# First units by halves, prefix tails carried over, new sample taps and a later residual chain in a hybrid decoder layer

## The edit

It has four parts. (1) In the first stage, the norm of the first 256 tokens is followed at once by the first two units on these tokens alone, then come the second norm and two more such halves, and the other token halves later; the mean is taken over eight matmuls on unfolded squares in place of one more addition on VectorE; the load of L2's first tokens waits for the third load of weights. (2) The last transposes and state products of L1 and L2 are issued in the first three units of the next stage, and the norms of the next stage's tokens stand at other units. (3) For B's sampled tokens, ScalarE copies the history of 3 rows and the 8 new rows side by side into a tile, so that each of the three taps is one instruction on VectorE and not two, and it also makes the two copies of history that VectorE made. (4) In the up projection B's second norm, its squares and h2 come one unit later, and the additions of squares stand ahead of the residual's scaling in a unit.

```diff
@@ -406,13 +407,18 @@
...
+    NT = {"L1": ((3, 7), (8, 13)), "L2": ((1, 6), (7, 12))}
     def pe_norm(pe, g, p):
...
             pe.wait_ge(aq.h, aq.of("ln", "nrs", *norm_before(g, p)))
-        for k in range(4):
-            o = pe.matmul(ps[:, 4, 0:w], c2048[:, :], NQ(g, p)[:, 0, k, 0:w], start=(k == 0), stop=(k == 3))
+        n = 8 if g == "L1" else 4
+        for k in range(n):
+            if k == 4:
+                pe.wait_ge(aq.h, aq.of("nsq", g, p, 3))
+            o = pe.matmul(ps[:, 4, 0:w], c2048[:, :], NQ(g, p)[:, k // 4, k % 4, 0:w], start=(k == 0), stop=(k == n - 1))
         o.then_inc(sx.h, sx.ev("nmean", g, p))
@@ -483,6 +489,40 @@
...
+    def pe_xhalf(pe, u, half, W, second):
+        g = "L1"
+        c = ORD[g][u]
+        if not second:
+            r0 = pe_pair(pe, 512, False, de, "tap", g, c)
+        else:
+            r0 = region["tap", g, c]
+        c0 = 256 if second else 0
+        for k in range(16):
+            if second and k % 4 == 0:
+                pe.wait_ge(dq.h, dq.of("hTq", k // 4))
+            o = pe.matmul(psf[:, r0 + c0:r0 + c0 + 256], W[:, (half * 16 + k) * 128:(half * 16 + k + 1) * 128],
+                          H[g][:, k, c0:c0 + 256], start=(k == 0), stop=(k == 15))
+        if second:
+            o.then_inc(mm.h, mm.ev("x", g, c))
+    early = {}
+    def pe_first(pe):
+        pe_norm(pe, "L1", 0)
+        pe.wait_ge(dq.h, dq.of("hT", "L1", 0))
+        early[0] = pe_w(pe)
+        for u in range(2):
+            pe_xhalf(pe, u, u, early[0], False)
+        pe_norm(pe, "L1", 1)
+        early[1] = pe_w(pe)
+        for u in range(2):
+            pe_xhalf(pe, 2 + u, u, early[1], False)
+        for u in range(2):
+            pe_xhalf(pe, u, u, early[0], True)
+        wfree[0] = mm.n
     def pe_lite_T(pe, g, u):
@@ -515,26 +555,39 @@
...
+    BEHIND = {"L2": "L1", "A": "L2"}
     def pe_lite(pe, g):
...
         for u in range(20):
-            if u % 2 == 0:
-                W = pe_w(pe)
-            pe_xunit(pe, g, u, u % 2, W)
-            if u % 2 == 1:
-                pe_wdone()
+            if g == "L1" and u < 4:
+                if u >= 2:
+                    pe_xhalf(pe, u, u % 2, early[1], True)
+                if u == 3:
+                    wfree[1] = mm.n
+            else:
+                if u % 2 == 0:
+                    W = pe_w(pe)
+                pe_xunit(pe, g, u, u % 2, W)
+                if u % 2 == 1:
+                    pe_wdone()
+            if g in BEHIND and u < 3:
+                pe_lite_tail(pe, BEHIND[g], u)
             if u == 2:
                 pe_decay(pe, g)
-            if u in (7, 14):
-                pe_norm(pe, {"L1": "L2", "L2": "A"}[g], 0 if u == 7 else 1)
+            for p in range(2):
+                if u == NT[g][p][1]:
+                    pe_norm(pe, {"L1": "L2", "L2": "A"}[g], p)
             if u >= 2:
...
                 pe_lite_St(pe, g, u - 3)
-        for u in (18, 19):
-            pe_lite_T(pe, g, u)
-            pe_lite_St(pe, g, u - 1)
-        pe_lite_St(pe, g, 19)
+    def pe_lite_tail(pe, g, u):
+        if u < 2:
+            pe_lite_T(pe, g, 18 + u)
+        pe_lite_St(pe, g, 17 + u)
@@ -908,7 +963,7 @@
...
                     pe_chain_mean(pe, "B", "m")
-                if u == 13:
+                if u == 14:
                     pe_chain_mean(pe, "B", "x")
@@ -967,8 +1022,7 @@
...
             if st == "n1":
-                for p in range(2):
-                    pe_norm(pe, "L1", p)
+                pe_first(pe)
             elif st[0] == "L":
@@ -1112,6 +1166,19 @@
...
             o = a.activation(b[:, 1:npr], psf[:, r:r + npr - 1], AF.Identity, scale=scw[:, c, 2:3])
+        if s:
+            x3 = psf[:, r + npr:r + npr + 128].rearrange("p (j t) -> p j t", t=8)
+            hs = sconv[:, c, :].rearrange("p (j k) -> p j k", k=3)
+            h = xh[u % 2]
+            if u == 0:
+                a.wait_ge(aux_in.h, aux_in.of("sconv"))
+            if u >= 2:
+                a.wait_ge(de.h, de.of("tap", g, ORD[g][u - 2]))
+            a.copy(h[:, :, 3:11], x3)
+            a.copy(h[:, :, 0:3], hs).then_inc(aq.h, aq.ev())
+            a.copy(hist_s[:, c, :], psf[:, r + npr - 3:r + npr])
+            a.wait_ge(aq.h, aq.n)
+            o = a.copy(hs, x3[:, :, 5:8])
         o.then_inc(aq.h, aq.ev("tap0", g, c))
@@ -1161,27 +1228,28 @@
...
             act_tap0(a, g, u)
+            if g in BEHIND and u < 3:
+                act_Stl(a, BEHIND[g], 17 + u)
             if u == 0:
...
                 act_silu(a, g, u - 1)
-            if 1 <= u <= 4:
-                act_nsq(a, nxt, 0, u - 1)
-            if u == 8:
-                act_nrs(a, nxt, 0)
-            if u == 15:
-                act_nrs(a, nxt, 1)
-            if 8 <= u <= 11:
-                act_nsq(a, nxt, 1, u - 8)
+            for p in range(2):
+                q0, m = NT[g][p]
+                if u == m + 1:
+                    act_nrs(a, nxt, p)
+                if q0 <= u <= q0 + 3:
+                    act_nsq(a, nxt, p, u - q0)
         act_silu(a, g, 19)
-        for u in range(16, 20):
-            act_Stl(a, g, u)
+        act_Stl(a, g, 16)
...
             act_tap0(a, g, u)
+            if g in BEHIND and u < 3:
+                act_Stl(a, BEHIND[g], 17 + u)
             if u == 0:
@@ -1413,9 +1481,9 @@
...
                              ).then_inc(aq.h, aq.ev("fg", g, c))
-                if 4 <= u < 12:
-                    act_sqx(a, "B", 2 * (u - 4))
-                    act_sqx(a, "B", 2 * (u - 4) + 1)
+                if 5 <= u < 13:
+                    act_sqx(a, "B", 2 * (u - 5))
+                    act_sqx(a, "B", 2 * (u - 5) + 1)
                 u += 1
@@ -1519,8 +1588,12 @@
...
             o = v.scalar_tensor_tensor(H[g][:, k, c0:c0 + w], x_row(g, p, k), nmp[:, k:k + 1], nrs[:, 0:w], MUL, MUL)
+            if (g, p) == ("L1", 1) and k in (3, 7, 11):
+                o.then_inc(dq.h, dq.ev("hTq", k // 4))
         if k1 == 16:
             o.then_inc(dq.h, dq.ev("hT", g, p))
+            if (g, p) == ("L1", 1):
+                dq.at["hTq", 3] = dq.n
@@ -1564,20 +1637,13 @@
...
         a3 = ac[:, npr:npr + 128].rearrange("p (j t) -> p j t", t=8)
-        x3 = bk[:, lead + npr:lead + npr + 128].rearrange("p (j t) -> p j t", t=8)
-        hs = sconv[:, c, :].rearrange("p (j k) -> p j k", k=3)
-        if u == 0:
-            v.wait_ge(aux_in.h, aux_in.of("sconv"))
-        v.tensor_copy(hist_s[:, c, :], bk[:, lead + npr - 3:lead + npr])
         for d in (1, 2, 3):
...
                 v.wait_ge(dq.h, dq.n)
-            v.scalar_tensor_tensor(a3[:, :, d:8], x3[:, :, 0:8 - d], w(3 - d), a3[:, :, d:8], MUL, ADD
-                                   ).then_inc(dq.h, dq.ev())
-            v.scalar_tensor_tensor(a3[:, :, 0:d], hs[:, :, 3 - d:3], w(3 - d), a3[:, :, 0:d], MUL, ADD
-                                   ).then_inc(dq.h, dq.ev())
-        v.wait_ge(dq.h, dq.n)
-        v.tensor_copy(hs, x3[:, :, 5:8]).then_inc(de.h, de.ev("tap", g, c))
+            o = v.scalar_tensor_tensor(a3, xh[u % 2][:, :, 3 - d:11 - d], w(3 - d), a3, MUL, ADD)
+            if d < 3:
+                o.then_inc(dq.h, dq.ev())
+        o.then_inc(de.h, de.ev("tap", g, c))
@@ -1611,15 +1679,13 @@
...
                 dve_evT(v, g, u - 2)
-            if 3 <= u <= 5:
-                dve_nadd(v, nxt, 0, u - 2)
-            if 10 <= u <= 12:
-                dve_nadd(v, nxt, 1, u - 9)
-            for p, u0 in ((0, 8), (1, 15)):
+            for p in range(2):
+                q0, m = NT[g][p]
+                u0 = m + 1
+                if q0 + 1 <= u <= q0 + 3:
+                    dve_nadd(v, nxt, p, u - q0)
                 if u0 < u <= u0 + 4:
                     dve_nout(v, nxt, p, 4 * (u - u0) - 4, 4 * (u - u0))
-        dve_evT(v, g, 18)
-        dve_evT(v, g, 19)
@@ -2008,14 +2076,14 @@
...
                 taps(c, g, u, 1)
+                if 6 <= u < 14:
+                    dve_accx(v, "B", 2 * (u - 6))
+                    dve_accx(v, "B", 2 * (u - 6) + 1)
                 if 3 <= u < 11:
...
                     dve_xn(v, "B", 2 * (u - 3) + 1)
-                if 5 <= u < 13:
-                    dve_accx(v, "B", 2 * (u - 5))
-                    dve_accx(v, "B", 2 * (u - 5) + 1)
-                if 14 <= u < 18:
-                    for f in range(4 * (u - 14), 4 * (u - 13)):
+                if 15 <= u < 19:
+                    for f in range(4 * (u - 15), 4 * (u - 14)):
                         dve_h2B(v, f)
@@ -2100,13 +2168,12 @@
...
             if st == "n1":
-                for k in range(1, 4):
+                for k in range(1, 3):
                     dve_nadd(v, "L1", 0, k)
...
                 dve_nadd(v, "L1", 1, 2)
-                dve_nadd(v, "L1", 1, 3)
                 dve_nout(v, "L1", 1, 0, 16)
@@ -2169,6 +2236,10 @@
...
             pool_conv(pl, g, u)
+            if g == "L2" and u == 18:
+                pl.wait_ge(dq.h, dq.of("hT", "L2", 1))
```

(25 more changed lines are left out.)

## The computation

```python
h = rms_norm(x, p["norm_mix_pre"])
proj = h @ p["w_in"]
a_u, a_v, z, xbc, dt_raw = ...
xbc, new_conv = causal_depthwise_conv(xbc, conv_state, conv_w, conv_b)  # 4 taps
xbc = jax.nn.silu(xbc)
...
y, new_state = ssd_scan(x, dt, a, bm, cm, init_state)
...
x = x + rms_norm(mix, p["norm_mix_post"])
f, new_ffn_conv = conv_ffn(rms_norm(x, p["norm_ffn_pre"]), ffn_conv_state, ...)
x = x + rms_norm(f, p["norm_ffn_post"])
```

## Baseline

| what | value |
|---|---|
| time, median of 3 runs | 2560.83 us |
| time of the profiled execution | 2567.33 us |
| span of it, slowest core (cores: 2536.9 to 2565.8) | 2565.8 us |
| TensorE busy | 2301.0 us (90%) |
| VectorE, ScalarE, GpSimd busy | 54%, 33%, 26% |
| mean granted TensorE clock, slowest core | 0.960 |
| chain that ended last: PE / DVE / DMA / issue | 68% / 12% / 7% / 7% |
| first x units (L1) begin | 46.35 us |
| TensorE waits on sample taps in B's x stage, 796 to 916 us | 17.7 us in 17 waits |
| TensorE waits for the sum of squares at the second norm of B's chain | 12.0 us |

### One profiled run, no edit

The page is one execution under the profiler, slowest core; times in us unless marked ns, Lnnn a source line. Parts: engine busy times, 40 slices in busy tenths (PEclk is TensorE's granted clock), DMA queues, the critical chain, the costliest instruction groups (busy, mean ns, idle before and its releaser), DMA issues.

```text
span 2565.8 us, 44420 instructions; the slowest of 8 cores (2536.9 to 2565.8 us)
## 1 busy us (share of the span) xinstructions
PE 2301.0 (90%) x15805; PEld 1480.0 (58%) x15905; DVE 1374.5 (54%) x2851; ACT 854.0 (33%) x1494; POOL 678.9 (26%) x733
## 2 busy tenths in 40 slices
PE   3888899988998899976999988999999999999994
PEld 1467787556545565554667534555555676446762
DVE  3657433784335844873321487688888986000113
ACT  2656442542224533552121333233333333111110
POOL 0336531550002732541200140122221220110223
PEclk9999898998999999997999998999999999999997
DMA  9777696337996973349959888866655896987997
GB/s 207 118 152 115 102 151 112 59 47 133 181 166 124 188 143 66 67 83 180 179 99 183 164 162 143 180 156 157 156 140 132 170 192 119 179 152 130 166 181 165
DMA packets 82440, 365.73 MB, mean 143 GB/s; under 512 B 9264, under 2 KB 17712, under 8 KB 57648
## 3 DMA queue, kind: packets, MB, share of 16 engines
q0 software_dynamic: 43056, 266.49, 61.5%
q1 hardware_dynamic: 34560, 79.62, 11.4%
q10 hardware_dynamic: 4608, 16.78, 1.7%
HBM read 569.47 MB, written 43.07 MB: 239 GB/s over the span
## 4 chain that ended last, share of the span: by engine, by line
PE 68%; DVE 12%; DMA 7%; issue 7%; ACT 3%; POOL 1%; POOLq 1%; SPq 0%; DVEq 0%; ACTq 0%
PE psum L906 23%; PE psum L850 10%; PE psum L929 9%; PE psum L481 7%; PE psum L564 5%; PE psum L788 4%; PE psum L611 3%; DMA t_wslot<-w_down 2%; DMA t_x1r<-x_A 1%; DVE t_caccb L1562 1%; DMA t_wv<-wsTs 1%; DMA t_xst<-xl 1%; DMA x_B<-t_mo 1%; DVE t_accw L1914 1%; DMA t_sjb<-sstT 1%
## 5 line engine op out<-in xcount | busy, mean ns | idle before, releaser
L906 PE MATMUL psum<-t_h,t_wslot 128*128 128x512 bf16 (+2 forms) x4209 | 701.4, 327 | 10.9 <-DVE t_fa L1976 9.2
L906 PEld LDWEIGHTS psum<-t_h,t_wslot 128*128 128x128 bf16 x4224 | 411.3, 97 | 300.9 <-issue 20.7
L929 PE MATMUL psum<-t_actT,t_wslot 128*128 128x321 bf16 (+1 forms) x1936 | 323.2, 328 | 10.7 <-DMA t_wslot<-w_down 9.0
L1408 ACT ACTIVATE t_fa<-psum,t_cpk 128x510 f32<-128x510 f32 (+2 forms) x264 | 175.7, 671 | 431.5 <-PE psum L906 324.6
L929 PEld LDWEIGHTS psum<-t_actT,t_wslot 128*128 128x128 bf16 x1936 | 187.8, 97 | 146.4 <-issue 15.3
L850 PE MATMUL psum<-t_mix,t_wslot 128*128 128x321 bf16 (+1 forms) x1525 | 257.2, 331 | 5.7 <-ACT t_accw L1357 3.1
L850 PEld LDWEIGHTS psum<-t_mix,t_wslot 128*128 128x128 bf16 x1536 | 151.8, 99 | 109.8 <-issue 5.3
L1965 DVE SCALAR_TENSOR_TENSOR t_fa<-psum,t_cpk,t_fa 128x510 f32<-128x510 f32 (+2 forms) x264 | 150.3, 569 | 96.7 <-ACT t_fa L1408 95.8
L2032 DVE TENSOR_TENSOR t_accf<-t_accf,t_sqf 128x510 f32<-128x510 f32 (+2 forms) x32 | 23.3, 730 | 329.5 <-ACT t_sqf L1436 329.5
L2151 POOL TENSOR_TENSOR t_cacc<-t_cacc,t_caccb 128x512 f32<-128x512 f32 (+2 forms) x88 | 116.5, 1325 | 239.4 <-DVE t_caccb L1562 142.2
L1976 DVE SCALAR_TENSOR_TENSOR t_fa<-psum,t_cpk,t_fa 128x510 f32<-128x510 f32 (+2 forms) x264 | 150.2, 569 | 18.7 <-DVE t_fa L1965 0.5
(11 more groups left out here) (307 smaller groups left out, 3572.9 us busy)
## 6 DMA issues: line engine op xcount, KB each, us to landing
t_wslot<-w_in POOLq DMA_DIRECT2D x76, 1024.0 KB, 10.9
t_wslot<-w_up POOLq DMA_DIRECT2D x62, 1024.0 KB, 10.0
t_wslot<-w_down POOLq DMA_DIRECT2D x64, 704.0 KB, 9.7
t_wslot<-w_out POOLq DMA_DIRECT2D x32, 1024.0 KB, 13.3
t_wslot<-w_v POOLq DMA_DIRECT2D x16, 1024.0 KB, 10.9
t_sj<-sstT POOLq DMA_DIRECT2D x32, 512.0 KB, 11.1
o_sst_s<-t_sj ACTq DMA_DIRECT2D x32, 512.0 KB, 7.0
t_xst<-xl SPq DMA_DIRECT2D x16, 512.0 KB, 14.9
```

The costliest lines, as they stand in the source:

```text
L906: o = pe.matmul(bk[:, 0:n], W[:, kk * 128:(kk + 1) * 128], h[:, k, c0:c0 + n], start=(k == 0), stop=(k == 15))
L929: o = pe.matmul(bk[ck][:, 0:n], W[:, k * 128:(k + 1) * 128], actT[g][:, kk, c0:c0 + n], start=(kk == 0), stop=(kk == 43))
L1408: a.activation(fa[q][z][:, o0:o0 + w], pb("fconv", g, c, z, ck)[:, 2:2 + w], AF.Identity, bias=fcw[:, ch, 3:4], scale=fcw[:, ch, 2:3]).the ...
```

## Timing with the edit

New time over old: 0.9859, so faster.

The changed kernel takes 2525.52 us (median of four runs; the lowest is 2522.11) against 2561.21 us before, a ratio of 0.9859 with a 95% interval of 0.9832 to 0.9885: 36 us less, 1.4%. In some executions, whatever the kernel, the cores of one die run at a lower clock; ratios leave those out, though medians and highest times may hold them.

What follows compares the result with a forecast made beforehand. The prediction took TensorE, 90% busy, as the bound, so its idle time counts. Terms 9 + 13 + 6 + 13 = 41 us off 2560.8 give 2520; it predicted 2521 us, range 2504 to 2543.

Steps and rivals of the forecast that it cites:

- Start: First stage: GpSimd is held by a late-draining transfer queue; holding back L2's tokens frees its first addition earlier, worth 9 us.
- Ends of the prefix stages: Tails of L1 and L2: filling TensorE's gaps of 10.1 and 11.0 us with units gives some 13 us for both.
- B's x stage: Three VectorE taps for six save 1.3 us, ScalarE's copies add nearly 1; period 5.2 to about 4.9 us, worth 6.
- Up projection: Additions one unit behind the squares shorten VectorE's unit and its waits; B's h2 may cost 3 us; net 13 us.
- The way to the other side: GpSimd stays blocked, B's units exceed 5.2 us, fuller TensorE gets a lower clock: about 2575 us; chance of slower 0.03.

## Looking back

### Why the prediction was right, and where it was not

The forecast was 2521 us, 40 us less than before, from a sum of four terms that comes to 41: 9 us at the start, 13 for the ends of the two prefix stages, 6 in B's x stage, and 13 in the up projection. The kernel took 2525.5 us. Three of the terms came out within 1.2 us, one of them, the start, with a cause that was only half right. The fourth, B's x stage, was nearly three times too large.

**What made the kernel faster.** TensorE did the same work, 2301.0 and 2304.9 us of it, and waited less in three places: the up projection became 14.1 us shorter, the two prefix stages with their ends 14.2 us, the start 9.1 us, each as a mean over the cores. With B's residual chain alone one unit later (its squares, second norm and h2), the old kernel's up projection became 13.1 us shorter (ratio 0.9929). With the last transposes and state products put back to the end of their own stage in the new kernel, the two prefix stages became 13.5 us longer, and the kernel took 14 us more than one on the same chip that carries them over and has the old taps.

**Start: the size was about right, the cause half right.** The prediction read GpSimd's 32 us under "issue" as a queue of transfers that drains late, and said that holding back the 2 MB of L2's tokens until the weights have landed would free it some 9 us earlier, and that the first units by halves would give nothing by themselves. The first transpose did come 9.1 us earlier, at 58.1 us. With the hold alone in the old kernel it came at 58.4 us, where a kernel on that chip without the hold had it at 64.7, so that the hold is worth between 6 and 9 us; with the halves but without the hold it came at 65.8 us, and both together have it no more than 1 us before the hold alone. But it was not the queue that held GpSimd: its first addition stood behind the drain that ends its first stage, and the drain waited until the three loads issued just before it had landed, 32.1 us later. With the drain moved ahead of the loads, and nothing else changed, the loads still took up to 29.4 us, yet GpSimd's first addition began at 52.2 us, as soon as VectorE had given it work, the transpose at 57.4 us on the mean, and the kernel was 0.34% faster (0.09 to 0.60). The hold works because it makes the loads land earlier, after 24.3 us with the hold alone; the order of two instructions does as much without it. No run has both.

**Ends of the prefix stages: right.** The prediction took 10.1 and 11.0 us from the last regular work to the next stage's first matmul, less 3.5 us of TensorE's own work in each, and said 13 us for both. Measured are 7.2 and 7.0 us, and with the transposes and state products put back the two stages are 7.0 and 6.5 us longer again.

**B's x stage: the failed step.** The prediction said that three taps on VectorE in place of six save 1.3 us in a unit, that ScalarE's copies give back nearly 1, and that the unit falls from 5.2 to 4.9 us, worth 6 us. The stage lost 2.3 us, and its steady unit grew to 5.31 us. With the old taps in the new kernel the unit was 5.21 us and the stage 1.4 us longer than with the new ones. One such unit after, from the timeline of all engines:

```profile
847.14 0.18 ACT L1179 COPY t_hist_s<-psum 128x3 f32<-128x3 f32 x1
847.35 0.20 ACT L1181 COPY t_sconv<-psum 128x48 f32<-128x48 f32 x1
847.65 0.75 DVE L1635 SCALAR_TENSOR_TENSOR t_cacc<-psum,t_cpk,t_cacc 128x512 f32<-128x512 f32 x1 [1.07 <-ACT t_sconv L1181]
...
848.91 1.26 POOL L1974 TENSOR_TENSOR t_accw<-t_accw,t_sqw 128x512 f32<-128x512 f32 x1
848.98 2.25 DVE L1643 SCALAR_TENSOR_TENSOR t_cacc<-t_xh,t_cpk,t_cacc 128x128 f32<-128x128 f32 x3
850.26 0.63 ACT L1452 ACTIVATE t_sqw<-t_mo 128x512 f32<-128x512 f32 x1 [1.72 <-POOL t_accw L1974]
850.82 0.88 ACT L1161 ACTIVATE t_cacc<-psum,t_cpk 128x640 f32<-128x640 f32 x1
```

The three new taps take 2.25 us here. In the stage's first units, where GpSimd has no residual to add, they take 1.25 us:

```profile
771.38 1.25 DVE L1643 SCALAR_TENSOR_TENSOR t_cacc<-t_xh,t_cpk,t_cacc 128x128 f32<-128x128 f32 x3
```

The longest single tap of the stage is 1.35 us where the median is 0.35 us, as this view of the line shows:

```profile
L1643 DVE SCALAR_TENSOR_TENSOR t_cacc<-t_xh,t_cpk,t_cacc x72: 341/352/1351, 771.4 to 897.7; 128x128 f32<-128x128 f32 x72
```

The 1.00 us between 2.25 and 1.25 is the time by which a tap that meets one of GpSimd's additions is longer: the tap reads both of its tensors from SBUF, and GpSimd's addition begins at 848.91, just ahead of it. The six old instructions meet the same addition, as these lines from the new kernel with the old taps show:

```profile
846.46 1.29 POOL L1968 TENSOR_TENSOR t_accw<-t_accw,t_sqw 128x512 f32<-128x512 f32 x1
846.72 0.32 DVE L1635 SCALAR_TENSOR_TENSOR t_cacc<-psum,t_cpk,t_cacc 128x96 f32<-128x96 f32 x1
846.95 0.85 DVE L1637 SCALAR_TENSOR_TENSOR t_cacc<-t_sconv,t_cpk,t_cacc 128x32 f32<-128x32 f32 x1
```

The three that read PSUM took 0.30 to 0.33 us at all times, beside the addition too; of the three that read SBUF alone, 0.24 to 0.26 us each, the one that met the addition took 0.85. Without an addition the six take 1.65 us and the three 1.25, a saving of 0.4 us; in a steady unit both take 2.25 us, a saving of nothing. This is the step that failed: the 1.3 us that three taps were to save are not there. What VectorE does save in a steady unit are the two copies that it gave to ScalarE: from its first tap on the prompt's rows to the end of the sampled tokens' work it needs 3.58 us in place of 3.95. Against these 0.37 us, it begins 2.14 us after ScalarE's first activation in place of 1.57, because it waits for ScalarE's copies: 0.57 us, where the prediction had nearly 1. Of these 0.2 us of loss the unit shows 0.1, as ScalarE's next unit begins 0.41 us before the taps end and not 0.31.

That GpSimd's addition is what delays VectorE shows in another place too. In the old kernel with the drain moved, GpSimd's first addition runs from 52.22 to 53.48 us, on top of an operation of VectorE with both inputs in SBUF; on the same chip without that move the addition comes only at 61.11 us. The same operation of VectorE, first with the drain moved, then without:

```profile
52.37 1.26 DVE L1537 TENSOR_TENSOR t_sm<-t_sm,t_arep 128x128 f32<-128x128 f32 x1
52.63 0.29 DVE L1537 TENSOR_TENSOR t_sm<-t_sm,t_arep 128x128 f32<-128x128 f32 x1
```

The Trainium skill says in "SBUF — State Buffer", Terms, that VectorE and GpSimd share a pair of ports whose lock is held for the whole instruction, so that "the loser **fully blocks**"; the trace agrees, since the delayed tap lasts about as long as the addition, 1.35 and 1.26 us. The prediction had not asked what a tap costs that no longer reads PSUM. No run took GpSimd's additions away from B's units, so the port is argued there from durations and overlap, while the missing gain itself is shown by the run with the old taps.

**Up projection: right.** The prediction named waits of 0.8, 3.8 and 12.0 us that end with VectorE, put them down to VectorE and ScalarE handing the squares to each other, and said that an addition one unit behind its squares takes them away, at the price of about 3 us of waiting for B's h2; net 13. After, the wait for the second norm is 2.74 us, the price is 3.4 us, and the stretch is 14.1 us shorter. The waits named add up to 10.4 us less on the slowest cores, and part of the rest is clock. Right behind the wait of 3.8 us the old kernel ran 31 matmuls in 9.72 us at a granted clock of 0.72, where 31 of them took 7.07 us just before, and over the whole stretch the clock rose from 0.93 to 0.97. The prediction did not count this.

**The total.** The terms sum to 41, and the cores reach the down projection 41 us earlier on the mean. That the sum fits is luck: about 1 us more than forecast from the ends of the stages, 1 us more from the up projection, and 2 us from two stretches that were not named made up for the 4 us missing in B's x stage. The time is that of the slowest core, and it fell by 36 us.

**The way to the other side.** The prediction feared that a fuller TensorE would be granted a lower clock. The opposite came: the mean granted clock of the eight cores rose from 0.959 to 0.968.

### What to carry to other kernels

Idle time under "issue" that ends at the landing of a transfer is worth a look at what stands between the two in the program: here a drain behind three loads cost up to the whole time that they took to land, 32 us, and the same drain ahead of them cost nothing that the profile shows. When two engines pass a value back and forth in each unit and a third waits, put the consumer one unit behind the producer: here that gave 13 us with no engine faster. Fewer instructions on VectorE are not faster by themselves: three taps in place of six took the same 2.25 us. Ask what each reads, and what GpSimd does at that moment.

### What the runs showed that was not expected

A drain on GpSimd waits for the transfers that GpSimd itself has issued: its first addition began at 64.02 us, after 32.05 us idle, when the longest of its loads took 32.1 us to land, and at 52.22 us with the drain ahead of the loads. On VectorE, an operation of 128 x 128 elements with both tensors in SBUF took 0.35 us alone and up to 1.35 us beside an addition of GpSimd.

The end of a stage without work for TensorE also costs clock. Before, the granted clock was 1.00 in the last regular units of L1, 0.55 while its last transposes and products waited for each other (150.6 to 156.4 us), and still 0.82 in the 13.6 us behind them; with these carried over it stayed at 1.00 from 139.5 to 155.0 us. With them put back, four transposes at the end of L1 took 0.58 us, right behind an idle time of 3.58 us, where four took 0.38 us before it. Not all of this is kept: after, TensorE waits 3.58 us at 160 us, in L2's first units, and the clock is 0.70 in the 5.6 us behind that wait. Over L2 it is 0.98 in place of 0.92.
